# Last layer's queries on 288 columns, attention memory on 512-byte steps, and a sequence loop written out

## The diff under test

Queries, gates, attention output and the output projection are held and computed on 288 columns (32 samples and 256 prompt tokens) where it was 304; keys and values stay on 304. The masks, scores and values of the meta queries are gone. Copies that must skip the meta columns are made in two instructions. The start of the attention's memory is rounded up to a multiple of 512 bytes from the start of the tile memory (288 bytes on), and some tiles move. The loop of the sample attention is written out on all engines.

```diff
+QTOK = N_SAMPLE + SEQ
+QUERIES = ((slice(0, N_SAMPLE), slice(0, N_SAMPLE)), (slice(N_SAMPLE, QTOK), slice(N_SAMPLE + N_META, TOK)))
...
-    s = Space(nc, m["common_end"])
+    s = Space(nc, SBUF_START + -(-(m["common_end"] - SBUF_START) // 512) * 512)
...
-    put("o", [P, MLA_HEADS, TOK])
+    put("o", [P, MLA_HEADS, QTOK])
+    put("half", [P, 2, P])
...
-    put("qn", [P, MLA_HEADS, TOK])
+    put("qn", [P, MLA_HEADS, QTOK])
...
-                        last = mm3(nc, psum[c % 2][:, 0:TOK], (w_hi[k][:, w], w_lo[k][:, w]), rhs(j), j == 0, j == kt - 1)
+                        last = mm3(nc, psum[c % 2][:, 0:width], (w_hi[k][:, w], w_lo[k][:, w]), rhs(j), j == 0, j == kt - 1)
...
+    width = lambda c: TOK if c < BIN0 else QTOK
...
-                nc.scalar.activation(of_b(j)[0], x[:, j, :], ACT.Copy, scale=g[:, 2, j:j + 1]).then_inc(b_high, 1)
+                for to, at in QUERIES:
+                    last = nc.scalar.activation(of_b(j)[0][:, to], x[:, j, at], ACT.Copy, scale=g[:, 2, j:j + 1])
+                last.then_inc(b_high, 1)
...
-                tiles = ((T1, 48, 176), (T2, 176, TOK), (T0, AT, AT + N))
...
-                nc.tensor.transpose(PL[0:N, 0:N], s[0:N, T0], eye[0:N, 0:N]).then_inc(pt_done.sem, 1)
...
-                nc.tensor.matmul(O[:, 0:N], v[0:N, 2, c], p_t[e][0:N, LOW.start:LOW.start + N], start=False, stop=True).then_inc(o_done.sem, 1)
...
-        pairs(FIRST, 0, False, True)
-        with eng.Fori(0, LOOPS) as i:
-            if chain:
-                chain.turn(i, per)
-            pairs(2 * i + 1, 1, True, True)
-            pairs(2 * i + 2, 0, True, True)
-        if chain:
-            chain.end(LOOPS)
-        pairs(DEC_BATCH - 1, 1, True, False)
+        for s in range(DEC_BATCH):
+            pairs(s, s % 2, s > FIRST, s < DEC_BATCH - 1)
         for k in range(STEPS):
             step(DEC_BATCH - 1, 1, k)
...
-            with sp.Fori(0, DEC_BATCH - 1) as s:
+            for s in range(DEC_BATCH - 1):
...
-            with pool.Fori(1, DEC_BATCH) as s:
+            for s in range(1, DEC_BATCH):
...
+        def added(c, bank):
+            for of, at in QUERIES:
+                last = nc.vector.tensor_tensor(x_at(c, at), x_at(c, at), bank[:, of], ALU.add)
+            return last
```

More of the change, by code:

```diff
@@ L84, in __init__ @@
     def __init__(self, eng, sem):
[L85 to L90, removed]
+        self.eng, self.sem, self.n = eng, sem, 0
     def __call__(self, ins):
@@ L94, in __call__ @@
         self.n += 1
[L95 to L102, removed]
+        self.eng.wait_ge(self.sem, self.n)
 class Space:
@@ L1337, in memory_mla @@
     put("rot", [P, P])
-    put("half", [P, 2, P])
     put("cos", [P, TOK])
@@ L1353, in memory_mla @@
     m["rs"] = t("rs", [P, TOK])
-    m["h_b"] = [(t(f"h_b_hi{j}", [P, TOK], F32R), t(f"h_b_lo{j}", [P, TOK], F32R)) for j in range(5)]
+    m["rs_q"] = t("rs_q", [P, QTOK])
+    m["h_b"] = [(t(f"h_b_hi{j}", [P, QTOK], F32R), t(f"h_b_lo{j}", [P, QTOK], F32R)) for j in range(4)]
     assert t.at <= s.at
-    put("qr", [P, Q_PAIRS, TOK])
+    put("qr", [P, Q_PAIRS, QTOK])
     at = s.at
@@ L1360, in memory_mla @@
     t = Space(nc, SBUF_START + KT * TOK * 4)
-    for name, shape in (("qs", [P, TOK]), ("t1", [P, TOK]), ("t2", [P, TOK]), ("q_sq", [P, 3, TOK]), ("k_sq", [P, 2, TOK]), ("rq", [P, 2, TOK]), ("rk", [P, 2, TOK]),
-                        ("p_t0", [P, 3 * P + T_PROMPT]), ("p_t1", [P, 3 * P + T_PROMPT]), ("mx0", [P, 3]), ("mx1", [P, 3]), ("sum0", [P, 3]), ("sum1", [P, 3]),
+    for name, shape in (("qs", [P, QTOK]), ("t1", [P, QTOK]), ("t2", [P, QTOK]), ("q_sq", [P, 3, QTOK]), ("k_sq", [P, 2, TOK]), ("rq", [P, 2, QTOK]), ("rk", [P, 2, TOK]),
+                        ("p_t0", [P, 3 * P + SEQ]), ("p_t1", [P, 3 * P + SEQ]), ("mx0", [P, 2]), ("mx1", [P, 2]), ("sum0", [P, 2]), ("sum1", [P, 2]),
                         ("r_all", [QROWS, MLA_HEADS, N_SAMPLE]), ("head_mask", [QROWS, MLA_HEADS]), ("krsq", [P, TOK])):
@@ L1372, in memory_mla @@
     t = Space(nc, at)
-    m["qa_hi"] = t("qa_hi", [P, LT, TOK], F32R)
-    m["qa_lo"] = t("qa_lo", [P, LT, TOK], F32R)
+    m["qa_hi"] = t("qa_hi", [P, LT, QTOK], F32R)
+    m["qa_lo"] = t("qa_lo", [P, LT, QTOK], F32R)
     m["rope_work"] = t("rope_work", [P, 2, TOK])
-    m["qa_sq"] = t("qa_sq", [P, LT, TOK])
-    m["qa_rs"] = t("qa_rs", [P, TOK])
-    m["h_b"] += [(t(f"h_b_hi{j}", [P, TOK], F32R), t(f"h_b_lo{j}", [P, TOK], F32R)) for j in range(5, 8)]
+    m["qa_sq"] = t("qa_sq", [P, LT, QTOK])
+    m["qa_rs"] = Space(nc, at - (Q_PAIRS - LT) * QTOK * 4)("qa_rs", [P, QTOK])
+    m["h_b"] += [(t(f"h_b_hi{j}", [P, QTOK], F32R), t(f"h_b_lo{j}", [P, QTOK], F32R)) for j in range(4, 8)]
     ring = SBUF_START + 3 * KT * TOK * 4
@@ L1384, in memory_mla @@
     big = KT * TOK * 4
+    for k, name in enumerate(("g_hi", "g_lo")):
+        m[name] = nc.alloc_sbuf_tensor_at(name, [P, KT, QTOK], F32R, offset=SBUF_START + (1 + k) * big)
     def region(at, end, tensors):
@@ L1397, in memory_mla @@
     after = big + 8 * TOK * 4 + 512 + UNIT * 4 + 2048
-    region(after, 3 * big - UNIT * 4, [("uk_stage3", [P, UNIT]), ("sum_4", [P, 256])])
+    region(after, 3 * big - UNIT * 4, [("uk_stage3", [P, UNIT]), ("sum_4", [P, 256]), ("new_mask", [QROWS, DEC_BATCH, N_SAMPLE])])
     region(after, 3 * big - UNIT * 4, [("kr_sq", [P, PAGES, ROPE]), ("o_s", [QROWS, LATENT]), ("pst", [P, PAGES + 1, QROWS])])
@@ L1419, in gain_split, with dense_stage @@
             lambda: nc.vector.scalar_tensor_tensor(lo, x, g, hi.bitcast(F32), op0=ALU.mult, op1=ALU.subtract).then_inc(low, 1))
-def dense_stage(nc, shared, m, psum, units, per, rhs, parts, ready, scalar_after=None, then=None, store=None):
+def dense_stage(nc, shared, m, psum, units, per, rhs, parts, ready, scalar_after=None, then=None, store=None, width=QTOK):
     kt, n = KT // per, sum(c for c, _ in parts)
@@ L1585, in _ @@
                     sp.dma_start(d["kv_out"][TILE_AT[tile]:TILE_AT[tile + 1], :], rows[0:TILE_N[tile], tile, :]).then_inc(kv_stored, 16)
+                if n == BIN + 11:
+                    sp.wait_ge(roped, 3)
+                    for name in ("cos", "sin"):
+                        sp.dma_start(m[name][:, 0:QTOK], d[name + "_q"]).then_inc(angles_in, 16)
             sp.wait_ge(kv_stored, 48)
+            sp.wait_ge(angles_in, 32)
         @block.gpsimd
@@ L1629, in sum_of, with latent_sum @@
                 nc.tensor.matmul(SUM[:, 0:TOK], m["ones"][:], m["latent_sq"][:, j % LT, :], start=j == 0, stop=j == KT - 1).then_inc(summed, 1)
-            def latent_sum(sq, done, out, bank):
+            def latent_sum(sq, done, out, bank, tokens):
                 pe.wait_ge(done, 1)
                 for j in range(LT):
-                    last = nc.tensor.matmul(bank[:, 0:TOK], m["ones"][:], sq[:, j, :], start=j == 0, stop=j == LT - 1)
+                    last = nc.tensor.matmul(bank[:, 0:tokens], m["ones"][:], sq[:, j, :], start=j == 0, stop=j == LT - 1)
                 last.then_inc(out, 1)
@@ L1658, in _ @@
                     rope_turn()
-                    latent_sum(m["latent_sq"], lat_sq, lat_sum, SUM)
+                    latent_sum(m["latent_sq"], lat_sq, lat_sum, SUM, TOK)
                 if c == BIN0 + 4:
@@ L1662, in _ @@
                 if c == BIN0 + 8:
-                    latent_sum(m["qa_sq"], qa_sq, qa_sum, KROT)
+                    latent_sum(m["qa_sq"], qa_sq, qa_sum, KROT, QTOK)
         @block.scalar
@@ L1684, in b_part, with root @@
                     act.wait_ge(h_used, j + 1)
-                nc.scalar.activation(of_b(j)[0], x[:, j, :], ACT.Copy, scale=g[:, 2, j:j + 1]).then_inc(b_high, 1)
-            def root(bank, out, done, count, width, rooted_):
+                for to, at in QUERIES:
+                    last = nc.scalar.activation(of_b(j)[0][:, to], x[:, j, at], ACT.Copy, scale=g[:, 2, j:j + 1])
+                last.then_inc(b_high, 1)
+            def root(bank, out, done, count, features, rooted_, tokens=TOK):
                 act.wait_ge(done, count)
-                nc.scalar.activation(out[:], bank[:, 0:TOK], ACT.Ln, bias=m["eps"][:, 0:1], scale=1.0 / width).then_inc(rooted_, 1)
+                nc.scalar.activation(out[:], bank[:, 0:tokens], ACT.Ln, bias=m["eps"][:, 0:1], scale=1.0 / features).then_inc(rooted_, 1)
                 act.wait_ge(rooted_, 1)
@@ L1723, in _ @@
                 split(n)
-            root(KROT, m["qa_rs"], qa_sum, 1, LATENT, qa_root)
+            root(KROT, m["qa_rs"], qa_sum, 1, LATENT, qa_root, QTOK)
             split(BIN + 11)
@@ L1742, in out @@
                 dve.wait_ge(blk_done, c + 1)
-                bank = psum[c % 2][:, 0:TOK]
+                bank = psum[c % 2][:, 0:width(c)]
                 if c < KV0:
@@ L1760, in low @@
                 hi, lo = of_b(j) if which == 2 else (h_hi[:, j, :], h_lo[:, j, :])
-                nc.vector.scalar_tensor_tensor(lo, x[:, j, :], g[:, which, j:j + 1], hi.bitcast(F32),
```

(113 more changed lines are left out.)

34 lines of the change are left out of this document (17 added, 17 removed).

## The program it belongs to

```python
xp = concatenate([meta_tokens, x_prompt], 1)          # 16 + 256 tokens
xp, ... = mamba_layer(xp, ...); xs, ... = mamba_layer(xs, ...)
kv_p = mla_kv_side(xp, ...); kv_s = mla_kv_side(xs, ...)   # rows for all tokens
r_p = key_inv_rms(kv_p, w_uk); r_past = past_key_inv_rms(cache_kv, page_table, w_uk)
for j in range(N_B_LAYERS):                            # one layer
    qp, gp = mla_query(xp, ...)                        # queries and gates
    op = mla_prompt_attention(qp, kv_p, r_p, w_uk, w_uv)
    xp = xp + (op * silu(gp)) @ b_w_out[j]
    qs, gs = mla_query(xs, ...)
    os = mla_sample_attention(qs, kv_s, r_s, r_past, cache_kv, page_table, w_uk, w_uv)
    xs = xs + (os * silu(gs)) @ b_w_out[j]
y_prompt = xp[:, N_META:]                              # meta tokens dropped here
return (y_prompt, xs, ...)
```

## Baseline

| what | value |
|---|---|
| median of three runs | 2325.52 us (2325.22 to 2327.51) |
| profiled execution, own time | 2325.8 us |
| profiled execution, span | 2324.0 us |
| PE busy | 2222.4 us, 96% |
| PEld busy | 1902.2 us, 82% |
| VectorE busy | 1348.7 us, 58% |
| ScalarE busy | 1113.1 us, 48% |
| POOL busy | 1078.9 us, 46% |
| mean granted clock | 0.977 |

### Profiler output for the unedited kernel

The page is one execution under the profiler, slowest core; times in us unless marked ns, Lnnn a source line. Parts: engine busy times, 40 slices in busy tenths (PEclk is TensorE's granted clock), DMA queues, the critical chain, the costliest instruction groups (busy, mean ns, idle before and its releaser), DMA issues. The chain is left out here.

```text
span 2324.0 us, 39399 instructions
## 1 busy us (share of the span) xinstructions
PE 2222.4 (96%) x13958; PEld 1902.2 (82%) x13958; DVE 1348.7 (58%) x2193; ACT 1113.1 (48%) x2840; POOL 1078.9 (46%) x712
## 2 busy tenths in 40 slices
PE   6999999999999999899998996999999999999799
PEld 5999989898989898699996874777777777777599
DVE  5766676767676767653125667565565655655510
ACT  4455544545454545553344454554554544545322
POOL 5665656565656565266770004533333323333165
PEclk8999999999999999899999996999999999999899
DMA  4564646464656566234442312202112122021544
GB/s 163 199 218 158 230 161 227 166 223 170 221 173 221 172 219 211 104 126 158 146 163 105 127 53 82 72 22 71 55 40 62 31 63 72 21 72 34 223 161 135
DMA packets 80349, 309.83 MB, mean 133 GB/s; under 512 B 14578, under 2 KB 21874, under 8 KB 54690
## 3 DMA queue, kind: packets, MB, share of 16 engines
q1 hardware_dynamic: 80162, 307.38, 39.5%
HBM read 279.56 MB, written 27.79 MB: 132 GB/s over the span
## 5 line engine op out<-in xcount | busy, mean ns | idle before, releaser
L703 POOL TENSOR_TENSOR w_lo<-raw,w_hi 128x1024 fp32r<-128x1024 f32 x218 | 540.3, 2500 | 369.4 <-ACT w_hi L915 369.3
L122 PE MATMUL bank<-h_hi,w_hi 128*128 128x304 f32 x1776 | 552.2, 311 | 15.7 <-DVE h_lo L334 6.2
L124 PE MATMUL bank<-h_hi,w_lo 128*128 128x304 f32 x1776 | 538.8, 303 | 0.0
L123 PE MATMUL bank<-h_lo,w_hi 128*128 128x304 f32 x1776 | 536.5, 302 | 0.0
L122 PE MATMUL bank<-b_hi,a_hi 128*128 128x512 f32 x896 | 363.0, 405 | 21.1 <-POOL a_lo L2447 8.2
L915 ACT ACTIVATE w_hi<-raw 128x1024 fp32r<-128x1024 f32 x216 | 216.6, 1050 | 343.5 <-PE bank L124 343.5
L122 PEld LDWEIGHTS bank<-h_hi,w_hi 128*128 128x128 f32 x1776 | 335.9, 189 | 30.9 <-DVE h_lo L334 7.7
L123 PE MATMUL bank<-b_lo,a_hi 128*128 128x512 f32 x896 | 356.2, 398 | 0.0
L124 PE MATMUL bank<-b_hi,a_lo 128*128 128x512 f32 x896 | 355.4, 397 | 0.0
L123 PEld LDWEIGHTS bank<-h_lo,w_hi 128*128 128x128 f32 x1776 | 337.0, 190 | 2.3 <-issue 1.7
L124 PEld LDWEIGHTS bank<-h_hi,w_lo 128*128 128x128 f32 x1776 | 336.5, 189 | 0.0
(11 more groups left out here) (384 smaller groups left out, 3941.7 us busy)
## 6 DMA issues: line engine op xcount, KB each, us to landing
raw<-in_a_units SPq DMA_DIRECT2D x112, 1024.0 KB, 5.1
raw<-in_b_in_units SPq DMA_DIRECT2D x20, 1024.0 KB, 4.9
past<-in_cache SPq DMA_DIRECT2D x64, 288.0 KB, 3.3
pt<-in_cache_t SPq DMA_DIRECT2D x64, 256.0 KB, 2.6
raw<-in_o_units SPq DMA_DIRECT2D x16, 1024.0 KB, 5.1
s_in<-in_state_in SPq DMA_DIRECT2D x31, 512.0 KB, 7.0
out_state_out<-s_in SPq DMA_DIRECT2D x31, 512.0 KB, 6.8
s_t<-in_state_t SPq DMA_DIRECT2D x15, 1024.0 KB, 6.4
```

Source lines behind the costliest of these rows:

```text
L122: nc.tensor.matmul(out, a[0], b[0], start=start, stop=False)
L123: nc.tensor.matmul(out, a[0], b[1], start=False, stop=False)
L124: return nc.tensor.matmul(out, a[1], b[0], start=False, stop=stop)
L703: nc.gpsimd.tensor_tensor(w_lo[u % 2][:, c], raw[u % 2][:, c], w_hi[u % 2][:, c].bitcast(F32), ALU.subtract).then_inc(lo_done, 1)
```

## On the chip

The kernel now needs 1.8% less time.

The changed kernel takes 2284.63 us (median of four, 2281.53 to 2285.95) where the kernel before takes 2325.37 us: 40.7 us less, ratio 0.9823 with a 95% interval of 0.9806 to 0.9840. The profiled execution after is the quickest of the four, with a span of 2279.7 us.

The account below looks back on a forecast made before the run. TensorE was taken to set the pace in every stage touched. Savings of 14, 8 and 4 us less a cost of 1 us gave 25 us off 2325.5, so 2300 us, range 2289 to 2311.

Parts of the forecast that it names:

- The shift of the attention's memory: Sample attention: start moved to 512 bytes, taken as neutral; at worst 2,688 products slow by 15 ns, giving back 40 us.
- The prompt attention: Prompt attention: about 64 small meta-query products of some 1,048 go and sums over queries narrow, about 4 us saved.
- The dense products: Query and gate projection, per-head queries, output projection: 2,016 products go from 304 to 288 columns, 7 ns each, 14 us saved.
- The loop: Sample attention's loop over sequences: written out, two TensorE waits and the slow stretches behind them go, about 8 us saved.
- The cost of 1 us for instructions in two halves: Column groups copied or added: two instructions instead of one for each, mostly off the path, costing 1 us.

Follow-up runs that it names:

- the run with the 64-byte step: The changed kernel with the attention memory starting 320 bytes past a 512-byte step, 192 bytes below that of the change: 2289.08 us.

## Looking back

### Why the gain was larger than forecast

The change has three parts, and alone they are worth 22.7 us (the 288 columns), 11.7 us (the start of the attention's memory, by undoing it) and 6.7 us (the loop, by undoing it). The forecast was 25 us in all, and 40.7 us were measured.

**The shift of the attention's memory was taken as neutral: wrong, and this is the step that failed.** It is worth 11.7 us. With the old start put back in the changed kernel, the time rose from 2284.63 to 2296.33 us and nothing else was different. The mechanism is the pace of the 2,688 products of 512 columns in the sample attention. Each of them streams in a right-hand tile, kept as a pair of rounded and residual part. In the kernel before, those whose right-hand tile starts 224 bytes past a 512-byte step of the tile memory leave TensorE 233.3 ns apart on average, and those on a step about 227. Eleven of fourteen pairs of tiles were off the step, 2,112 products; 6 ns each is 12.7 us. Moving nine of those pairs, with a few small tiles and nothing else, in the kernel before took 8.1 us off, with the moved ones at 227.7 ns and the two left behind at 233.1 ns in the same execution. The 2296.33 us with the old start put back lie inside the forecast range of 2289 to 2311; it is the shift that took the time below it. Why a start off the step costs TensorE time is not shown. The numbers that would have priced it were in the trace before: the tiles on a step and those off it differ by 6 ns in the distance between starts. The forecast looked at one pace, 0.23 us at two digits, and asked whether the shift might slow it, not what it was now.

**The prompt attention was put at 4 us: a term of the right kind, and too small.** The narrowing alone took 12.5 us off that stage. The forecast counted the removed work as 64 products as the code writes them, and set it against 1,048 records in 185 us busy. That share is 11 us; the step from there to 4 us had no number behind it but TensorE's idle 8%, read as slack that would swallow part of the saving. The count was short as well: an f32 product stands in the trace as two records (a turn as one), and the removed ones stand in the trace before as 112. Lines by shape in the prompt attention of the kernel before (count, busy us, mean ns):

```profile
L1969 PE MATMUL bank<-p_t,v_t 16*128 16x16 f32 x32 | 4.9, 226 | 0.0
...
L1942 PE MATMUL bank<-k_t,qn 128*128 128x16 f32 x32 | 4.7, 221 | 0.0
...
L1959 PE MATMUL bank<-ident,s 16*16 16x16 f32 x16 | 2.9, 181 | 0.0
L1946 PE MATMUL bank<-kr_t,qr 64*128 64x16 f32 x32 | 2.4, 218 | 0.0
```

None of the four groups exists after the change. They are short in columns (16) but not in time, and their records overlap neighbours, so the sum of 14.9 us busy is an upper bound. Nor did the idle time swallow any of it: at about the same clock (0.96 with the nine pairs of tiles moved and 304 columns, 0.95 with the narrowing as the only change) the stage has 165.0 and 154.9 us of TensorE work, 10 us less, and lasts 184.4 and 173.9 us, 10.5 us less. The rest of the 12.5 us fits the clock, 0.93 before and 0.95 with the columns narrowed, which was not tried by itself.

**The dense products, 14 us at 7 ns each: right, slightly too large.** They went from 0.139 to 0.133 us, and 2,016 times 6 ns is 12 us. The three stages lost 5.5, 2.3 and 4.4 us, 12.2 us in all, with the narrowing alone. Had the load of the weights and not the columns set their pace, it would have stayed at 0.139 us.

**The loop, 8 us: right, slightly too large.** The forecast was two pauses and a stretch of slow products behind each. Writing the loop out alone in the kernel before took 6.8 us off, and restoring it in the changed kernel added 6.7 us. The pauses, 2.3 to 2.9 us each, stand at the loop's two turns back in all four traced kernels with the loop, and none is left in those without it. The slow stretch of about 3.4 us is not behind each of them: the granted clock fell to 0.5 behind six of the eight pauses, in the kernel with the loop restored behind one of two. The Trainium skill, in "Runtime: NRT & Kernel Launch" under "Instruction fetch mechanics", says that a taken branch breaks the sequential prefetch of instructions, and that a target outside the window already held has to be fetched before execution goes on. The traces agree as to the place of the pauses; that a fetch is what they wait for is not shown, since the trace names no releaser.

**The cost of 1 us for instructions in two halves:** too small to be told apart in any run.

### What to carry to other kernels

Before a stage of thousands of equal products is left alone, take the distance between their starts to the nanosecond and sort it by operand tile: tiles that differ only in where they start show at once whether placement costs anything. A loop's turn on a saturated engine can cost more than its pause, here 2.3 to 2.9 us, since the clock fell behind six of eight of them. In a stage that TensorE bounds nearly alone, price removed work by its records in the trace and their busy time as an upper bound (here 14.9 us, where about 10 came off at the same clock), not by the calls in the code, and do not discount it by the idle share unless a wait is shown to grow.

### What the runs showed of the hardware

The start of the moving operand within a partition changes the pace of a 512-column fp32r product: 226.7 to 227.4 ns on a 512-byte step from the start of the tile memory, 229.2 ns at 320 bytes past one, and 233.3 ns at 224 bytes past one. Two of the pairs on a step, those read right behind products of another shape, still average 231 ns; why is open. The Trainium skill's page "SBUF — State Buffer" says, under "Operand start alignment", that an operand must start at a multiple of its element size, and that this is about legality, not speed. All three starts here are legal, and their paces differ by up to 3%. That the step must be 512 bytes is not shown. The tile memory itself begins at byte 16512, which is 128 past a multiple of 512, so the fast tiles lie on multiples of 128 by absolute address, the middle ones on multiples of 64, and the slow ones on multiples of 32. The narrowed operand of the output projection, whose sixteen rows of 1152 bytes start on every multiple of 128, runs at 133 to 134 ns for every row. So a step of 128 bytes fits both; a start on a multiple of 128 that is not a step of 512 was not tried for the 512-column products. In the kernel before, the rows of that stage have 1216 bytes and start on every multiple of 64, and the pace goes from 137 to 142 ns by row, 139.2 on average, in an order that the start of the row alone does not explain. In the run with the 64-byte step, unmoved tiles that follow moved ones were also off 227 ns (229.5 ns for the last pair but one), so a start seems to tell on products behind it; why stays open.

The untouched first stage, up to the last layer, took 1037.2 to 1043.8 us over the eight profiled executions, with the same products on TensorE in all of them. Differences between spans of single executions of under 7 us are therefore read by stage here, and not as a whole.
